# The reciprocal of the softmax denominator on ScalarE, pooling's last steps issued later, side tables loaded behind X

### What is the reference?

```python
def _layer(x, ...):
    z = x @ w_in                                   # 3584 columns
    q, k, v, gb, gc, h, pin = jnp.split(z, idx, -1)
    # A: sliding-window (128) GQA, 16 q heads, 4 kv heads, hd 64, sinks, relative bias
    s = einsum(q, k) * ATTN_SCALE + bias           # masked outside the window
    m = jnp.maximum(jnp.max(s, -1), sink)
    p = jnp.exp(s - m)
    p = p / (jnp.sum(p, -1) + jnp.exp(sink - m))
    a = einsum(p, v)
    # B: short gated convolution
    c = gb * _dwconv3(gc * h, conv_w)
    # C: pooling, 4 groups of 128 channels, trailing windows w = 2, 4, 8, 16
    d = win_sum(pin, w) / cnt - pin
    pm = (d @ pool_w[g]) * pool_scale
    x = _ln(DEEPNORM_ALPHA * x + concat([a, c, pm]) @ w_o, ln1_g, ln1_b)
    up = _dwconv3(x @ w_up, ffn_conv_w); g, val = split(up)
    x = _ln(DEEPNORM_ALPHA * x + (silu(g) * val) @ w_down, ln2_g, ln2_b)
```

### What was edited?

Three parts. (1) The reciprocal of the denominator, on VectorE before, becomes exp(-ln(den)) on ScalarE, and the multiplication by it (`pv_out`) is issued one step later, behind the second half of the next scores. (2) The last two steps of a pooling tile, the subtraction on VectorE (`fin`) and the group's matmul (`fin2`), are deferred by two and four ticks, not by none and two; the difference is held in the pooling rows of H instead of a scratch buffer. (3) X's first 128 tokens are loaded last, as a group of their own; the first slab is loaded behind X's first quarter; the side tables, before on the SyncE and ScalarE queues from the start, are loaded by SyncE behind a wait for that last part of X.

```diff
@@ -35,6 +35,7 @@
          [8, 9, 10, 11, 0, 1, 2, 3, 4, 5, 6, 7], [12, 13, 14, 15, 8, 9, 10, 11]]
 GRP = [[(128, 512), (512, 896), (896, NT)], [(256, 512), (512, 896), (896, NT)]]
 XGR = [(0, 512), (512, 896), (896, NT)]
+XLD = [(128, 512), (512, 896), (896, NT), (0, 128)]
 XW = NT - 128
 NSLOT = 4
 
...
@@ -443,6 +444,7 @@
 
         def defer(n, fn):
             deferred.append((ctr["n"] + n, fn))
+            deferred.sort(key=lambda t: t[0])
 
         def blks(lo, hi):
             return range(lo // 128, (hi - 1) // 128 + 1)
@@ -514,19 +516,21 @@
                         SM.plan.append((("dl", l, i), [(w_dl[l, i, h], 4) for h in range(2)], 512))
 
         def load_x(i, c0, c1):
-            lo, hi = XGR[i]
+            lo, hi = XLD[i]
             P.dma("pool", lambda e: e.dma_start(out=X_t[:, c0:c1, lo:hi], in_=xg[i][:, c0:c1, :]),
                   writes=[r for c in range(c0, c1) for r in Xr(c, lo, hi)])
 
-        SM.load_next()
         for c in range(0, 16, 4):
             load_x(0, c, c + 4)
+            if c == 0:
+                SM.load_next()
         SM.load_next()
         load_x(1, 0, 8)
         load_x(1, 8, 16)
         load_x(2, 0, 8)
         load_x(2, 8, 16)
         SM.load_next()
+        load_x(3, 0, 16)
         SM.load_next()
 
         load("sp", ident_f[:, :], ident_d, ["ident_f"])
@@ -534,11 +538,6 @@
         load("sp", skd_s[:, 0:2], sinkd, ["skd"])
         load("sp", smask[:, :], smask_d, ["smask"])
         load("sp", prat[:, :], prat_d, ["prat"])
-        load("act", cw_s[:, :, :], conv_w, ["cw"])
-        load("act", psc_s[:, :, :], pool_scale, ["psc"])
-        load("act", stc[:, :, :, :], s_conv, ["stc"])
-        load("act", stp[:, :, :, :], s_pool, ["stp"])
-        load("act", lnp_s[:, :, :], lnp, ["lnp"])
         P.dve(lambda e: e.tensor_copy(out=ident_b[:, :], in_=ident_f[:, :]), reads=["ident_f"], writes=["ident_b"])
         P.dve(lambda e: e.memset(oned_b[:, :], 1.0 / D), writes=["oned_b"])
         P.dve(lambda e: e.memset(oned_f[:, :], 1.0 / D), writes=["oned_f"])
@@ -547,9 +546,6 @@
               reads=["sk"], writes=["nsk"])
         P.dve(lambda e: e.tensor_scalar(out=skd_s[:, 2:4], in0=skd_s[:, 0:2], scalar1=-1.0, scalar2=None, op0=ALU.mult),
               reads=["skd"], writes=["nskd"])
-        P.dve(lambda e: e.tensor_scalar(out=lna_s[:, :, :], in0=lnp_s[:, :, :], scalar1=ALPHA, scalar2=None, op0=ALU.mult),
-              reads=["lnp"], writes=["lna"])
-
         def evict_q(t, ps, psr, lo, hi):
             P.act(lambda e: e.activation(out=Hap(t, lo, hi), in_=ps[:, 0:hi - lo], func=AF.Copy, scale=SCALE),
                   reads=[psr], writes=Hr(t, lo, hi))
@@ -643,7 +639,11 @@
                             P.pe(lambda e, rap=rap, lap=lap, bank=bank, ab=ab, ch=ch: e.matmul(
                                 PSB[bank][ab * 64:ab * 64 + 64, 0:4 * nq], lhsT=lap, rhs=rap, start=(ch == 0), stop=(ch == 1)),
                                 reads=[lres, ("PT", u % 2, ab)], writes=[("ps", bank)])
-                P.dve(lambda e: e.reciprocal(out=rden[:, 0:4 * nq], in_=PSB[3][:, 0:4 * nq]), reads=[("ps", 3)], writes=["rden"])
+                P.act(lambda e: e.activation(out=rden[:, 0:4 * nq], in_=PSB[3][:, 0:4 * nq], func=AF.Ln), reads=[("ps", 3)], writes=["rden"])
+                P.act(lambda e: e.activation(out=rden[:, 0:4 * nq], in_=rden[:, 0:4 * nq], func=AF.Exp, scale=-1.0), reads=["rden"], writes=["rden"])
+
+            def pv_out(u):
+                gp, q0, nq = units[u]
                 P.dve(lambda e: e.tensor_tensor(out=H_t[:, 4 * gp:4 * gp + 4, q0 - 128:q0 - 128 + nq],
                                                 in0=PSB[7][:, 0:4 * nq].rearrange("p (j q) -> p j q", j=4),
                                                 in1=rden[:, 0:4 * nq].rearrange("p (j q) -> p j q", j=4), op=ALU.mult),
@@ -664,7 +664,9 @@
                 yield
                 if u < nu:
                     scores(u, 1)
-                    yield
+                if u >= 2:
+                    pv_out(u - 2)
+                yield
                 if 1 <= u <= nu:
                     transp(u - 1, 1)
                     yield
@@ -824,22 +826,19 @@
                     oo = o + H - a
                     P.add("pool", lambda e, cur=cur: e.tensor_tensor(out=cur[:, oo:oo + 16], in0=cur[:, oo:oo + 16], in1=prat[:, g * 16:(g + 1) * 16], op=ALU.mult),
                           reads=["prat", curr], writes=[curr])
-                dt_, dtr = bufs[lvl % 2]
-                dtb = dt_.bitcast(BF16)
-
-                def fin(cur=cur, curr=curr, dtb=dtb, dtr=dtr, a0=a0, a0r=a0r, a=a, m=m, o=o):
-                    P.dve(lambda e: e.scalar_tensor_tensor(out=dtb[:, 0:m], in0=cur[:, o:o + m], scalar=1.0 / wsz, in1=a0[:, o:o + m],
-                                                           op0=ALU.mult, op1=ALU.subtract), reads=[curr, a0r], writes=[dtr])
-
-                def fin2(dtb=dtb, dtr=dtr, a=a, m=m):
+                def fin(cur=cur, curr=curr, a0=a0, a0r=a0r, a=a, m=m, o=o):
+                    P.dve(lambda e: e.scalar_tensor_tensor(out=Hap(12 + g, a, a + m), in0=cur[:, o:o + m], scalar=1.0 / wsz, in1=a0[:, o:o + m],
+                                                           op0=ALU.mult, op1=ALU.subtract), reads=[curr, a0r], writes=Hr(12 + g, a, a + m))
+
+                def fin2(a=a, m=m):
                     ps2, ps2r = ps_next()
-                    P.pe(lambda e: e.matmul(ps2[:, 0:m], lhsT=pw_s[:, l * 4 + g, :], rhs=dtb[:, 0:m], start=True, stop=True),
-                         reads=[dtr, "pw"], writes=[ps2r])
+                    P.pe(lambda e: e.matmul(ps2[:, 0:m], lhsT=pw_s[:, l * 4 + g, :], rhs=Hap(12 + g, a, a + m), start=True, stop=True),
+                         reads=["pw"] + Hr(12 + g, a, a + m), writes=[ps2r])
                     P.act(lambda e: e.activation(out=Hap(12 + g, a, a + m), in_=ps2[:, 0:m], func=AF.Copy, scale=psc_s[:, g, l:l + 1]),
                           reads=[ps2r, "psc"], writes=Hr(12 + g, a, a + m))
-                fin()
                 if hi != NT:
-                    defer(2, fin2)
+                    defer(2, fin)
+                    defer(4, fin2)
                 tick()
                 if hi == NT:
                     so = 16 + NP - lo
@@ -848,17 +847,20 @@
                     sv = stp[:, l, g, :].rearrange("p (s r) -> p s r", r=15)
                     P.dve(lambda e: e.tensor_copy(out=pv_[:, :, 0:14], in_=sv[:, :, 1:15]), reads=["stp"], writes=[("pst", g)])
                     P.dve(lambda e: e.tensor_copy(out=pv_[:, :, 14], in_=a0[:, so:so + 4]), reads=[a0r], writes=[("pst", g)])
-                    ws_ = small[:, 72:76]
+                    ws_ = small[:, 72 + 4 * (g % 2):76 + 4 * (g % 2)]
+                    wsr = ("sm2", g % 2)
                     P.dve(lambda e: e.tensor_reduce(out=ws_, in_=sv[:, :, (0 if wsz == 16 else 16 - wsz):15], axis=AX.X, op=ALU.add),
-                          reads=["stp"], writes=["sm2"])
-                    P.dve(lambda e: e.tensor_tensor(out=ws_, in0=ws_, in1=a0[:, so:so + 4], op=ALU.add), reads=[a0r, "sm2"], writes=["sm2"])
-                    ds_ = dtb[:, m:m + 4]
-                    P.dve(lambda e: e.scalar_tensor_tensor(out=ds_, in0=ws_, scalar=1.0 / wsz, in1=a0[:, so:so + 4], op0=ALU.mult, op1=ALU.subtract),
-                          reads=[a0r, "sm2"], writes=[dtr])
-
-                    def fin3(dtb=dtb, dtr=dtr, a=a, m=m):
-                        fin2(dtb, dtr, a, m + 4)
-                    defer(2, fin3)
+                          reads=["stp"], writes=[wsr])
+                    P.dve(lambda e: e.tensor_tensor(out=ws_, in0=ws_, in1=a0[:, so:so + 4], op=ALU.add), reads=[a0r, wsr], writes=[wsr])
+                    def fin3(a=a, m=m):
+                        fin2(a, m + 4)
+
+                    def fin1(fin=fin, a0=a0, a0r=a0r, a=a, m=m, so=so, ws_=ws_, wsr=wsr):
+                        fin()
+                        P.dve(lambda e: e.scalar_tensor_tensor(out=Hap(12 + g, NP, NT), in0=ws_, scalar=1.0 / wsz, in1=a0[:, so:so + 4], op0=ALU.mult, op1=ALU.subtract),
+                              reads=[a0r, wsr], writes=Hr(12 + g, NP, NT))
+                    defer(2, fin1)
+                    defer(4, fin3)
 
         def ln_group(l, which, gi, lag, final):
             lo, hi = GRP[l][gi]
@@ -1041,17 +1043,27 @@
             allxT = [("xT", c, b) for c in range(16) for b in range(1, 11)]
 
             def aux_loads():
-                load("sp", dtab[0:64, :], dtab_d, ["dtab"])
+                gate = Xr(15, 0, 128) if l == 0 else []
+
+                def gload(dst, src, res):
+                    P.dma("sp", lambda e: e.dma_start(out=dst, in_=src), reads=gate, writes=res)
+                gload(Gt[:, 0:8, :], gtab[:, 0:8, :], [("G", 0)])
+                gload(dtab[0:64, :], dtab_d, ["dtab"])
                 load("pool", kmask[:, :], kmask_d, ["kmask"])
                 load("pool", kcT[:, :, :, :], ckT[l], [("kcT", s) for s in range(NS)])
```

(20 more changed lines are left out.)

### What did one profiled run look like?

The page is one execution under the profiler, slowest core; times in us unless marked ns, Lnnn a source line. Parts: engine busy times, 40 slices in busy tenths (PEclk is TensorE's granted clock), DMA queues, the critical chain, the costliest instruction groups (busy, mean ns, idle before and its releaser), DMA issues.

```text
span 3142.4 us, 53418 instructions; the slowest of 8 cores (3136.2 to 3142.4 us)
## 1 busy us (share of the span) xinstructions
PE 2901.9 (92%) x18644; PEld 1784.2 (57%) x18644; DVE 1629.0 (52%) x3521; ACT 915.0 (29%) x1950; POOL 534.7 (17%) x777
## 2 busy tenths in 40 slices
PE   4968799899999999999989777898999999999996
PEld 2634455455555555555555444575666666666663
DVE  0257745655445635553561286556663564464356
ACT  0333303633113302310353243226330231131136
POOL 1120104500000000000063301035000000000016
PEclk9988899999999999999999888899999999999998
DMA  9511262353343344334328211533544443544433
GB/s 167 94 16 26 44 175 41 55 91 61 63 78 67 57 72 74 67 57 79 67 59 203 52 28 28 140 79 55 95 72 78 82 70 67 92 70 70 83 66 108
DMA packets 84823, 239.30 MB, mean 76 GB/s; under 512 B 9504, under 2 KB 30512, under 8 KB 84016
## 3 DMA queue, kind: packets, MB, share of 16 engines
q0 software_dynamic: 61424, 191.42, 36.0%
q1 hardware_dynamic: 22272, 43.83, 4.5%
q10 hardware_dynamic: 864, 0.63, 0.1%
HBM read 408.93 MB, written 20.75 MB: 137 GB/s over the span
## 4 chain that ended last, share of the span: by engine, by line
PE 84%; DVE 6%; issue 3%; POOL 3%; ACT 2%; DMA 2%; DVEq 0%; ACTq 0%; POOLq 0%
PE ps L192 84%; DVE xT L192 4%; POOL s L192 1%; DMA X<-xg 1%; ACT xT L192 1%; DVE scr L192 1%; ACT scr L192 1%; POOL xT L192 0%; POOL scr L192 0%; DMA slab<-w_in 0%; DVE small L192 0%; DVE H L192 0%; ACT X L192 0%; DVEq L187 0%; POOL slab L192 0%
## 5 line engine op out<-in xcount | busy, mean ns | idle before, releaser
L192 PE MATMUL ps<-X,slab 128*128 128x386 bf16 (+6 forms) x10944 | 1768.8, 324 | 51.7 <-DMA X<-xg 43.4
L192 PEld LDWEIGHTS ps<-X,slab 128*128 128x128 bf16 x10944 | 1077.6, 99 | 729.7 <-issue 112.3
L192 PE MATMUL ps<-H,slab 128*128 128x384 bf16 (+2 forms) x5760 | 926.2, 320 | 0.0
L192 DVE SCALAR_TENSOR_TENSOR scr<-ps,fcw_s,scr 128x384 f32<-128x384 f32 (+2 forms) x1056 | 628.6, 596 | 405.9 <-ACT scr L192 348.1
L192 PEld LDWEIGHTS ps<-H,slab 128*128 128x128 bf16 x5760 | 565.5, 98 | 331.8 <-issue 7.3
L192 ACT ACTIVATE scr<-ps,fcw_s 128x384 f32<-128x384 f32 (+2 forms) x528 | 296.7, 564 | 1073.7 <-DVE ps L192 739.4
L192 DVE TENSOR_TENSOR xT<-xT,ps 128x384 f32<-128x384 f32 (+3 forms) x535 | 260.1, 534 | 205.4 <-PE ps L192 202.0
L192 POOL DMA_DIRECT2D slab<-w_up x176 | 93.7, 533 | 961.4 <-PE ps L192 961.4
L192 DVE TENSOR_TENSOR H<-scr 128x384 bf16<-128x384 f32 (+4 forms) x278 | 145.1, 524 | 110.4 <-ACT scr L192 82.6
L192 ACT ACTIVATE xT<-xT,small 128x256 bf16<-128x256 f32 (+2 forms) x306 | 129.8, 489 | 238.3 <-DVE small L192 237.5
L192 POOL TENSOR_TENSOR s<-s,xT 128x384 f32<-128x384 f32 (+2 forms) x168 | 161.3, 960 | 32.4 <-DVE xT L192 22.7
(11 more groups left out here) (118 smaller groups left out, 965.2 us busy)
## 6 DMA issues: line engine op xcount, KB each, us to landing
slab<-w_up POOLq DMA_DIRECT2D x176, 512.0 KB, 6.7
slab<-w_dn POOLq DMA_DIRECT2D x96, 384.0 KB, 5.2
slab<-w_in POOLq DMA_DIRECT2D x56, 512.0 KB, 9.1
slab<-w_o POOLq DMA_DIRECT2D x32, 512.0 KB, 7.2
xT<-xr SPq DMA_DIRECT2D x16, 580.0 KB, 10.1
xT<-spill SPq DMA_DIRECT2D x16, 516.0 KB, 9.6
slab<-w_dl POOLq DMA_DIRECT2D x16, 512.0 KB, 6.6
xT<-gtab SPq DMA_DIRECT2D x4, 1024.0 KB, 15.3
```

What stands on the lines that cost most here:

```text
L192: bi = getattr(engobj, name)(*a_, **k_)
```

### How long did it take before?

| | us |
|---|---|
| median of 3 runs (lowest to highest) | 3306.56 (3146.21 to 3460.84) |
| the profiled execution's own time | 3143.95 |
| its span, slowest core (all cores) | 3142.4 (3136.2 to 3142.4) |
| TensorE busy in the span | 2901.9 (92%) |
| VectorE / ScalarE / GpSimd busy | 1629.0 / 915.0 / 534.7 |

### What was predicted before the run?

The prediction took VectorE, in order, to set the pace in the attention stages, and saturated DMA engines at the start; 85 us idle, 25 us clock and 18 us start, together 128 us off 3143.95, gave 3015 us, 8 in 10 between 2960 and 3080.

### What happened to the run time?

Run time went down by 5.3%.

The changed kernel ran at 2976.92 us (median); against the kernel before the ratio is 0.9467, 95% interval 0.9439 to 0.9494. The profiled execution took 2975.6 us where the one before took 3143.95 us.

What follows compares the result with a forecast made beforehand.

Steps and rivals of the forecast that it cites:

- VectorE sets the pace there: In the two attention stages, VectorE, working in order, holds up TensorE: 38 reciprocals of 3.03 us, plus waits for GpSimd.
- standing still for GpSimd: VectorE's waits for pooling's window sums, 24 tiles at 4.20 us or a little less: 70 to 100 us lost.
- The sum: Whole kernel: 85 us of idle, 25 us of clock and 18 us at the start, together 128 us off 3143.95 us.
- The cost on ScalarE: Attention stages: 38 pairs of logarithm and exponential at 1.4 us, about 50 us on an engine busy 95 of 260 us.
- No new table loads: ScalarE: no further table loads expected from switching between logarithm and exponential; only five in all before.
- The rival in which two loads per unit eat the gain: ScalarE: alternating table sets, two 1.283 us loads per unit, 38 units, 98 us; ending near 3160 us; chance of slower 0.04.
- The idle time taken back: TensorE in the two attention stages: two thirds of 127.6 us idle, 85 us, recovered; the rest is chain latency.
- The clock: Attention stages: lower clock level in about 28% of 520 us; recovering half of slow matmuls' cost gives 25 us.
- The start: Before the first scores: X's smaller first group and side tables no longer competing recover 18 of 43.4 us idle.

### Why was the prediction right?

**The main cause.** The kernel became 168 us faster in the profiled executions, and 150.9 us of that came because VectorE no longer holds up attention's scores: TensorE's waiting until VectorE had read them fell from 69.9 to 6.2 us. The two stages in which attention is interleaved with pooling and convolution, each from its first score to the first matmul of the output projection, took 598.3 us before and 447.4 us after. With the reciprocal moved to ScalarE and its multiplication issued one step later, and nothing else changed, they shortened by 96.9 us; with pooling's last steps issued later, and nothing else changed, by 57.4 us; together by 150.9 us. The third part, the changed loads at the start, gave 19.7 us; 2.2 us were given back elsewhere.

**VectorE sets the pace there: right, for both of the reasons given.** The prediction named 115.0 us of reciprocals and 70 to 100 us of standing still for GpSimd. The reciprocals went as forecast. The standing still was 65.1 us by the trace before (0.5 us after): smaller than estimated, since 4.20 us was taken from one of the longer waits and carried to all 24 pooling tiles, where the mean was 2.7 us. The sum did not use this figure. The two waits that the prediction read together, 4.60 us of TensorE and 4.20 us of VectorE, belong to different tiles. The 4.60 us ended behind a reciprocal of 3.35 us and a standing still of 3.08 us, one after the other:

```profile
195.91 3.35 DVE L192 RECIPROCAL xT<-ps 128x512 f32<-128x512 f32 x1
...
200.28 2.84 POOL L192 TENSOR_TENSOR xT<-xT 128x402 f32<-128x402 f32 x3 [7.17 <-DVE xT L192]
203.22 0.56 DVE L192 SCALAR_TENSOR_TENSOR xT<-xT 128x388 bf16<-128x388 f32 x1 [3.08 <-POOL xT L192]
```

So one wait held both causes. GpSimd's own wait of 7.17 us before these sums ended with a copy that VectorE made behind the reciprocal; VectorE's next instruction was the subtraction that needs the result of the sums.

In the stages 57.4 us came back for 65.1 us of standing still, and 96.9 us for 115.0 us of reciprocals; the second gain includes that of the later multiplication, 18 us by its loss in the changed kernel. Standing still does not always cost that much: with the multiplication issued at once VectorE stood 45.3 us longer before the multiplications, for these 18 us.

**The cost on ScalarE: right.** A pair was put at 1.4 us for 512 columns. In the changed kernel's timeline one took 0.58 us for the logarithm and 0.63 us for the exponential, and the stages' ScalarE time rose by 41.3 us, to 252.6 of 447.4 us. No new table loads: five before and five after. The Trainium skill ("ScalarE: Activation LUTs", section "Table sets: the hidden batching unit") says that one set holds both exp and ln, so that a switch between the two costs no load; the trace agrees, with these five loads. The rival in which two loads per unit eat the gain is thereby out.

**The idle time taken back: a term that was too small.** The prediction took two thirds of 127.6 us, 85 us, and left the rest to the latency of scores, exponential and transpose. Measured: 104.6 us came back, 23.0 us stayed. Why less of this latency shows than was thought is only argued: a dense tile of 16 matmuls (2.8 us) lies between two steps. A part rests on the order: with the multiplication issued at once instead of one step later the stages were 18 us longer. The prediction counted the removal of the reciprocal and not this reordering.

**The clock: the other term that was too small.** It was put at 25 us, half of what slow matmuls were thought to cost. The same matmuls took 46.3 us less, at a granted clock of 0.99 and 0.93 instead of 0.89 and 0.86. In the kernel before, 16 matmuls of 392 columns took 5.27 us just after waits of 1.48 and 1.50 us for VectorE, with only small matmuls between; the last line is the granted clock of that stretch:

```profile
1995.40 0.67 PE L192 MATMUL ps<-xT 128*64 128x16 bf16 x8 [1.48 <-DVE H L192]
...
1997.75 0.27 PE L192 MATMUL ps<-H,xT 64*128 64x4 bf16 x8 [1.50 <-DVE H L192]
1997.95 5.27 PE L192 MATMUL ps<-X,slab 128*128 128x392 bf16 x16
...
1998.00:2003.00 5.00, 5.00 (x18) 2.38 (x17) 0.38 (x2) 0.00 (x0) 0.00 (x0) 0.51 0.92 287
```

This is the lower of the two levels, 1.2 GHz. In the changed kernel the same dense tile, with 0.41 us of waiting just before it, took 2.83 us at a granted clock of 1.00 (second line, its stretch):

```profile
1825.08 2.83 PE L193 MATMUL ps<-X,slab 128*128 128x392 bf16 x16
...
1825.00:1828.00 3.00, 3.00 (x30) 1.70 (x32) 0.49 (x2) 0.40 (x2) 0.00 (x0) 1.00 0.52 151
```

Over the stages of four kernels the two fall together: idle 127.6 us and busy 470.7 us in the kernel before, 84.5 and 456.4 with pooling's part alone, 61.8 and 439.7 with the reciprocal's part alone, 23.0 and 424.4 in the changed one. An idle TensorE was thus paid for twice here, in the wait and in slower matmuls.

**The start: right in size, and its cause is now sharper.** 18 us were forecast from two reasons, X's smaller first group and the tables out of the way; 19.7 us were measured. With the tables loaded from the start again the whole gain was gone (first score at 121.5 us, the same as before), so the smaller first group gives nothing by itself. Whether holding the tables back gives the whole gain by itself was not tried. The DMA queues in the first 60.5 us of the kernel before and of the changed one show what the tables cost (packets, MB, share of 16 engines; q0 carries X and weights, q1 what SyncE issues: 2.1 MB of bias table, about 1 MB of copies of the key and value caches to the outputs, smaller tables):

```profile
q0 software_dynamic: 5136, 6.06, 77.4%
q1 hardware_dynamic: 1456, 3.84, 23.5%
```

```profile
q0 software_dynamic: 9229, 8.74, 106.2%
q1 hardware_dynamic: 656, 0.12, 1.5%
```

Before, q1 took 23.5% of saturated engines, 14 us of 60.5 us. Without it the queue of X moved 8.74 MB instead of 6.06 MB in the same time. From 8 to 30 us of the kernel before, the two queues were served almost the same number of packets, 1030 of q0 and 1041 of q1, but those of q1 carried 3.22 MB and those of q0 1.47 MB. The Trainium skill ("DMA: Bandwidth & Descriptors", section "Queues, rings and completion order") says that each engine takes turns, packet by packet, between the queues that have work for it; these packet counts agree. Loads that nobody needs yet are served beside those that TensorE waits for.

**The sum.** 18 + 85 + 25 = 128 us were forecast, 19.7 + 104.6 + 46.3 = 170.6 us measured in these stretches, less 2.2 us given back elsewhere. All three terms erred the same way, so the forecast did not come near by errors that cancel.

### What carries over to other kernels?

On an engine that runs in order, count the time it stands still for another engine beside its work, and look at what is issued behind it: a step whose input comes late belongs behind work that is ready. When a long operation moves to an engine with room, issue its consumer a step later, or part of the gain is lost (18 us here). At the start, where the DMA engines are saturated, try holding back loads whose reader comes later, and copies to outputs.

### What was not expected of the hardware?

The reciprocal of 512 columns from PSUM took 3.35 us on VectorE, where a multiplication of as many columns took 0.69 us: nearly five times as long. As logarithm and exponential on ScalarE it took 0.58 + 0.63 us.
